# x laid out by channels, constants in one DMA, layer 0's K by chunks, half of y stored by channels

**Profiler page.** The page is one execution under the profiler, slowest core; times in us unless marked ns, Lnnn a source line. Parts: engine busy times, 40 slices in busy tenths (PEclk is TensorE's granted clock), DMA queues, the critical chain, the costliest instruction groups (busy, mean ns, idle before and its releaser), DMA issues.

```text
span 2178.8 us, 35572 instructions; the slowest of 8 cores (2173.4 to 2178.8 us)
## 1 busy us (share of the span) xinstructions
PE 2085.4 (96%) x12154; PEld 1031.5 (47%) x12380; DVE 1027.7 (47%) x2125; ACT 754.4 (35%) x1511; POOL 220.7 (10%) x420
## 2 busy tenths in 40 slices
PE   3999999999999999999999999999999999999998
PEld 2554444444454444444445544444444544444445
DVE  2387666221248785521136867532023877652112
ACT  3344425320235432531043442443023454263102
POOL 1001110111101000111100100011110100000100
PEclk7999999999999999999999999999999999999999
DMA  9649795888535654599834844578983484345512
GB/s 179 125 110 159 113 174 87 142 148 149 100 68 130 124 91 84 85 155 155 137 56 98 171 84 87 87 115 144 149 131 49 121 151 70 68 78 87 93 34 78
DMA packets 75951, 243.17 MB, mean 112 GB/s; under 512 B 10240, under 2 KB 11776, under 8 KB 75776
## 3 DMA queue, kind: packets, MB, share of 16 engines
q0 software_dynamic: 59904, 213.02, 57.5%
q1 hardware_dynamic: 15872, 27.85, 4.2%
HBM read 422.31 MB, written 12.65 MB: 200 GB/s over the span
## 4 chain that ended last, share of the span: by engine, by line
PE 80%; DVE 8%; issue 6%; DMA 3%; ACT 2%; DVEq 0%; POOL 0%; SPq 0%; ACTq 0%; POOLq 0%
PE psum L618 80%; DVE s_C L1205 2%; DMA s_arena<-x 1%; DMA s_wslot<-w_ada 1%; DVE s_ftiles L1205 1%; DVE s_p0t L1205 1%; DMA s_wslot<-w_in 1%; DVE s_arena L1212 1%; DVE s_C L1208 1%; DVE s_vw_ext L1205 0%; ACT s_arena L954 0%; ACT s_u_fm L954 0%; DVE s_arena L1208 0%; DVEq L93 0%; ACT L954 0%
## 5 line engine op out<-in xcount | busy, mean ns | idle before, releaser
L618 PE MATMUL psum<-s_u_fm,s_wslot 128*128 128x512 bf16 x4237 | 976.9, 380 | 26.8 <-DMA s_wslot<-w_in 11.5
L618 PEld LDWEIGHTS psum<-s_u_fm,s_wslot 128*128 128x128 bf16 x4352 | 418.7, 98 | 505.2 <-issue 34.2
L618 PE MATMUL psum<-s_arena,s_wslot 128*128 128x512 bf16 x1994 | 474.4, 379 | 3.2
L618 PEld LDWEIGHTS psum<-s_arena,s_wslot 128*128 128x128 bf16 x2048 | 199.4, 98 | 238.0 <-issue 1.9
L1208 DVE SCALAR_TENSOR_TENSOR s_x_fm<-psum,s_modfm,s_x_fm 128x512 f32<-128x512 f32 x128 | 95.7, 750 | 399.5 <-PE psum L618 399.5
L954 ACT ACTIVATE s_ftiles<-psum 128x512 f32<-128x512 f32 x224 | 133.7, 597 | 376.0 <-PE psum L618 375.9
L954 ACT ACTIVATE s_tmpb<-psum 128x512 bf16<-128x512 f32 x256 | 151.7, 596 | 269.2 <-PE psum L618 268.2
L618 PE MATMUL psum<-s_wslot,s_u_fm 128*128 128x512 bf16 x992 | 229.0, 379 | 1.7
L954 ACT ACTIVATE s_ftiles<-s_x_fm 128x512 bf16<-128x512 f32 x108 | 63.5, 622 | 302.1 <-DVE s_x_fm L1208 302.1
L954 ACT ACTIVATE s_arena<-psum 128x512 bf16<-128x512 f32 x144 | 83.7, 593 | 198.3 <-PE psum L618 198.1
L618 PEld LDWEIGHTS psum<-s_wslot,s_u_fm 128*128 128x128 bf16 x1024 | 98.2, 98 | 108.3
(11 more groups left out here) (142 smaller groups left out, 1730.4 us busy)
## 6 DMA issues: line engine op xcount, KB each, us to landing
s_wslot<-w_in POOLq DMA_DIRECT2D x104, 512.0 KB, 9.2
s_wslot<-w_ff POOLq DMA_DIRECT2D x104, 512.0 KB, 7.7
s_wslot<-w_ada POOLq DMA_DIRECT2D x96, 512.0 KB, 11.4
s_wslot<-poolm POOLq DMA_DIRECT2D x36, 512.0 KB, 5.4
s_wslot<-w_branch POOLq DMA_DIRECT2D x24, 512.0 KB, 9.4
s_arena<-w_ff POOLq DMA_DIRECT2D x24, 512.0 KB, 15.6
c_out<-s_Cout SPq DMA_DIRECT2D x32, 258.0 KB, 8.5
s_wslot<-w_out POOLq DMA_DIRECT2D x16, 512.0 KB, 6.8
```

Of the source, the lines that this page charges most:

```text
L618: return t_.matmul(out, lhsT=lhsT, rhs=rhs, start=start, stop=stop)
```

**Timings so far.**

| what | value |
|---|---|
| time, median of 3 | 2179.95 us (2179.18 to 2181.14) |
| profiled execution: its span | 2178.8 us, core 4 |
| spans of the 8 cores | 2173.4 to 2178.8 us |
| PE busy | 2085.4 us, 96% |
| DVE, ACT, POOL busy | 47%, 35%, 10% |
| PE's part of the chain that ended last | 80% |
| weight queue q0 | 213.02 MB, 57.5% of 16 engines |
| hardware queue q1 | 27.85 MB, 4.2% |
| PE busy in 20 to 30, 30 to 40, 40 to 50 us | 2.92, 1.70, 1.19 us |
| PE busy in 100 to 150 us | 49.23 us |
| PE busy in 2100 to 2140, 2140 to 2160 us | 39.77, 19.89 us |

**Reference program.**

```python
def trunk_layer(x, cond, ...):
    mod = (jax.nn.silu(cond) @ w_ada + b_ada)[:, None, :]
    sh1, sc1, gt1, sh2, sc2, gt2 = jnp.split(mod, 6, axis=-1)
    u = rmsnorm(x, g_norm1) * (1 + sc1) + sh1
    proj = u @ w_in                        # q, k, v, gates and others
    ...                                    
    x = x + gt1 * (merged @ w_out)
    u2 = rmsnorm(x, g_norm2) * (1 + sc2) + sh2
    x = x + gt2 * (jnp.square(jax.nn.relu(u2 @ w_ff1)) @ w_ff2)
    return x, ...

y_prompt = rmsnorm(xc, g_final)
y_sample = rmsnorm(xs, g_final)
```

**Patch.** x comes by channels straight into `x_fm` in eight loads, each 2 chunks by 512 tokens, and `x_tile` goes. Nine constants come in one load behind the fourth of x. GpSimd queues weights without a wait for x. In layer 0 the K matmuls of six tiles run by chunks between the pieces of the modulation, both halves interleaved, and q runs whole ahead of the gates. The first half's y is made by VectorE by channels and stored so; the host lays out x and turns this half of y. Cut to its core:

```diff
-            for t in range(2):
-                q.wait_ge(x_ld[t].pre(0))
             load_to(("ada", 0, 3, 1))
...
-            for t in range(NT):
-                if t == 4:
-                    for p in range(2):
-                        q.wait_ge(LOADS[NUM["ada", 0, 3, p]][3])
-                s_.dma_start(out=x_tm[t], in_=x_in[tok(t), :]).then_inc(x_ld[t].sem, 16)
-                if t == 3:
-                    for dst, src in ((masks[:].rearrange("p a b -> p (a b)"), masks_in), (keep[:], keep_in),
...
+            for i in range(8):
+                h, c = i // 4, i % 4 * 2
+                s_.dma_start(out=x_fm[:, c:c + 2, half(h)], in_=x_in[h, :, c * 512:c * 512 + 1024].rearrange("p (c t) -> p c t", c=2)).then_inc(x_ld[i].sem, 16)
+                if i == 3:
+                    s_.dma_start(out=consts_sb[:], in_=consts_in).then_inc(consts.sem, 16)
+            q.wait_ge(LOADS[NUM["q", 0, 1]][3])
...
-            for i in range(8):
-                x_tile(i)
-            mean_square(0, 0, 0)
-            q.wait_ge(a_sc.pre(0))
-            for k, (ng, p) in enumerate(ADA0):
+            def ada0(k):
+                ng, p = ADA0[k]
...
+            def k_head(tiles, chunks):
+
+                for kc in chunks:
+                    for i in tiles:
+                        n, h = i % 4, i // 4
+                        wv, ld = weight("k", 0, n // 2)
+                        q.wait_ge(ld)
+                        q.wait_ge(a_u.at(0, u_place(0, 0, h, kc)))
+                        ps = tile(("kf", 0, i), ev(0, "kf", i)) if kc == 0 else bank("kf", 0, i)
+                        m = mm(ps, wv[:, kc, n % 2 * 128:n % 2 * 128 + 128], u_fm[:, kc, half(h)], kc == 0, kc == KC - 1)
+                        if kc == KC - 1:
+                            m.then_inc(p_kf.sem, 1)
...
+            mean_square(0, 0, 0)
+            q.wait_ge(a_sc.pre(0))
+            ada0(0)
+            ada0(1)
+            k_head(range(4), (0, 1))
+            mean_square(0, 0, 1)
+            ada0(2)
+            ada0(3)
+            k_head(range(4), (2, 3))
+            k_head((4, 5), range(4))
+            for k in (4, 6):
+                ada0(k)
+                ada0(k + 1)
+                k_head(range(6), (k, k + 1))
...
+                if l == 0:
+                    proj_fm(0, "kf", ("k", 0), p_kf, (6, 7))
+                    proj_fm(0, "q", ("q", 0), p_q, range(8))
+                    gates(0)
+                    proj_tm(0, "v", ("v", 0), p_v, None, range(4))
...
-                        else:
-                            mean_square_by_tokens(0)
-                    if i > 13 and l == depth - 1:
-                        for k in range(8) if i == 14 else range(8, 12):
+                        mean_square(l + 1, 0, 0)
+                    if i == 15 and l == depth - 1:
+                        for k in range(4):
                             y_tile(k)
...
+            def y_by_channels(c):
+                q.wait_ge(a_rs.at(depth, 0))
+                q.wait_ge(p_ff1.at(depth - 1, 63))
+                q.wait_ge(d_xf.at(depth - 1, c * 2 if c < 4 else 4 + c))
+                stt(y_fm[:, c, :], x_fm[:, c, half(0)], gfin[:, c:c + 1], rs_t[0], ALU.mult, ALU.mult).then_inc(d_yf.sem, 1)
...
+            for c in range(0, KC, 2):
+                q.wait_ge(d_yf.pre(c + 1))
+                s_.dma_start(out=yfm_out[:, c * 512:c * 512 + 1024].rearrange("p (c t) -> p c t", c=2), in_=y_fm[:, c:c + 2, :]).then_inc(y_st.sem, 16)
```

More of the change, by code:

```diff
@@ L67 @@
 POOL, POOLCOLS = _pool_plan()
+CONST = {}
+NCONST = 0
+for _name, _n in (("keep", 4), ("gn", DEPTH * 2 * KC), ("bada", DEPTH * 48), ("ident", 128), ("masks", 256), ("minit", DEPTH * 32),
+                  ("pscale", DEPTH * 4), ("gsgu", DEPTH * 4), ("gfin", KC)):
+    CONST[_name] = slice(NCONST, NCONST + _n)
+    NCONST += _n
 class Sig:
@@ L153, in build_program @@
     w_ff2 = din("w_ff2", [DEPTH, 16, 128, HALF])
-    gfin_in = din("gfin", [128, KC])
-    y_out = dout("y", [T, D])
+    yfm_out = dout("yfm", [128, KC * 512])
+    y_out = dout("y", [512, D])
     c_out = dout("c_out", [DEPTH, 4, 2, 128, 4 * 129])
@@ L169, in build_program @@
         p0t = sb("p0t", [128, 2, NT, 512], BF16)
-        ident = sb("ident", [128, 128])
+        consts_sb = sb("consts", [128, NCONST])
+        ident, keep, gfin = (consts_sb[:, CONST[n]] for n in ("ident", "keep", "gfin"))
+        masks = consts_sb[:, CONST["masks"]].rearrange("p (a b) -> p a b", a=2)
+        minit = consts_sb[:, CONST["minit"]].rearrange("p (a b c) -> p a b c", a=DEPTH, b=4)
+        gn = consts_sb[:, CONST["gn"]].rearrange("p (a b c) -> p a b c", a=DEPTH, b=2)
+        bada = consts_sb[:, CONST["bada"]].rearrange("p (a b) -> p a b", a=DEPTH)
+        pscale = consts_sb[:, CONST["pscale"]].rearrange("p (a b) -> p a b", a=DEPTH)
+        gsgu = consts_sb[:, CONST["gsgu"]].rearrange("p (a b) -> p a b", a=DEPTH)
         ident_bf = sb("ident_bf", [128, 128], BF16)
-        masks = sb("masks", [128, 2, 128])
         ones_mean_bf = sb("ones_mean_bf", [128, 128], BF16)
@@ L244, in build_program @@
         merged = arena[:, 5 * 4096:7 * 4096].rearrange("p (c t) -> p c t", c=8)
-        x_tm = [arena[:, i * 2048:(i + 1) * 2048].bitcast(F32) for i in range(NT)]
-        u_flat = u_fm[:].rearrange("p c t -> p (c t)")
-        y_tm = [u_flat[:, i * 2048:(i + 1) * 2048].bitcast(F32) for i in range(4)] + x_tm[0:4]
+        y_fm = u_fm[:].rearrange("p c t -> p (c t)").bitcast(F32).rearrange("p (c t) -> p c t", c=KC)
+        y_tm = [arena[:, i * 2048:(i + 1) * 2048].bitcast(F32) for i in range(4)]
         hff_lo = arena[:, 0:4 * 4096].rearrange("p (c t) -> p c t", c=16)
@@ L292, in build_program @@
                 ("kt", 3), ("v", 5), ("v", 7), ("kt", 5), ("kt", 7)]
+        D_EV0, A_EV0 = ([(st, i + k) for st, i in (("kf", 0), ("kf", 2), ("kf", 4), ("kf", 6), ("q", 0), ("q", 2), ("q", 4), ("q", 6), ("v", 0),
+                                                   ("v", 2), ("kt", 0), ("kt", 2), ("v", 4), ("v", 6), ("kt", 4), ("kt", 6))] for k in range(2))
+        D_EV0 += D_EV[16:]
         A_EV += [("xp", i) for i in (1, 3, 5, 7)]
@@ L295, in build_program @@
         A_EV += [("ya", i) for i in range(8)] + [("yc", i) for i in (1, 3, 5, 7)]
+        A_EV0 += A_EV[16:]
         consts = sig("consts", step=16)
-        ident_ld, cond_ld = sig("ident_ld", step=16), sig("cond_ld", step=16)
-        x_ld = [sig(f"x_ld{i}", step=16) for i in range(NT)]
+        cond_ld = sig("cond_ld", step=16)
+        x_ld = [sig(f"x_ld{i}", step=16) for i in range(8)]
         w_ld = [sig(f"w_ld{i}", step=16) for i in range(NSLOT + 6)]
@@ L323, in build_program @@
         d_init = sig("d_init")
-        d_ev = sig("d_ev", per=len(D_EV), head=4)
-        d_x1 = sig("d_x1")
+        d_ev = sig("d_ev", per=len(D_EV))
+        d_yf = sig("d_yf")
         d_mod, d_mod0 = sig("d_mod"), sig("d_mod0")
@@ L350, in build_program @@
         a_sc = sig("a_sc")
-        a_ev = sig("a_ev", per=len(A_EV), head=4)
-        a_x1 = sig("a_x1")
+        a_ev = sig("a_ev", per=len(A_EV))
         a_sq = sig("a_sq", per=32)
@@ L368, in ev, with u_place, x_loaded @@
         def ev(l, stage, i):
-            return d_ev.at(l, D_EV.index((stage, i))) if (stage, i) in D_EV else a_ev.at(l, A_EV.index((stage, i)))
-        YT = [(t, cg) for t in range(4) for cg in range(2)] + [(t, cg) for cg in range(2) for t in range(4, 8)]
+            d_order, a_order = (D_EV, A_EV) if l else (D_EV0, A_EV0)
+            return d_ev.at(l, d_order.index((stage, i))) if (stage, i) in d_order else a_ev.at(l, a_order.index((stage, i)))
+        HEAD = [(0, 0), (0, 1)] + [(h, c) for h in range(2) for c in range(4) if h or c > 1]
+        HEAD += [(h, c + k) for c in (4, 6) for h in range(2) for k in range(2)]
+        def u_place(l, w, h, c):
+            return w * 16 + (HEAD.index((h, c)) if l == 0 and w == 0 else h * 8 + c)
+        def x_loaded(h, c):
+            return x_ld[h * 4 + c // 2].pre(0)
+        YT = [(t, cg) for cg in range(2) for t in range(4, 8)]
         def ev_tail(i):
             return (d_ev, a_ev)[i % 2].at(depth, i // 2)
-        def ev_head(i):
-            return (d_ev, a_ev)[i % 2].pre(i // 2) if i < 8 else (d_x1, a_x1)[i % 2].pre(i // 2 - 4)
         def h_idx(s):
@@ L441, in build_program, with assign @@
         turn = [0, 0]
-        def assign(key, *blocks, low=False):
+        def assign(key, *blocks, low=False, bank=None):
             ORDER.append((key, blocks))
-            if low:
+            if bank is not None:
+                BANK[key] = bank
+            elif low:
                 BANK[key] = 4 + turn[1] % 4
@@ L468, in assign_ada @@
             assign(("ada", l, ng), ("ada", l, ng, 0), ("ada", l, ng, 1))
-        for i in range(8):
-            assign(("x", i))
-        assign(("ms", 0, 0, 0))
+        for h in range(2):
+            assign(("ms", 0, 0, h))
         ADA0 = [(w + k // 2, k % 2) for k in range(4) for w in (0, 2)]
-        for ng, p in ADA0:
```

(223 more changed lines are left out.)

69 lines of the change are left out of this document (20 added, 49 removed).

**After the run.** New time over old: 1.0027, so close to no change.

The changed kernel took 2185.55 us (median of 11; 2179.95 before). The ratio is 1.0027, 95% interval 1.0018 to 1.0037: 5.9 us slower, where 2171.0 had been forecast. The ratio leaves out the executions in which the cores of a die ran longer at a lower granted clock, and so the 5.9 us are not the difference of the two medians. The profiled execution spans 2181.3 us on its slowest core, 6.

What follows compares the result with a forecast made beforehand. It took the first 100 us, waiting for DMA, and the last 45, with TensorE busy, as the places that change: 2179.95 - 8.3 (end) - 0.7 (head) gives about 2171; predicted 2171.0 us, range 2156 to 2178.

Steps and rivals of the forecast that it cites:

- The tail: Last 45 us: eight of sixteen y tiles leave TensorE, their replacement work fits VectorE's slack; -8.3 us.
- x lands last: Head: x, at a small DMA share, lands near 53 us; six of eight modulation pieces wait; head +2 us.
- The rounds: Head, after x lands: three serial rounds of modulation pieces, norms and matmuls, 6 to 8 us each; K ends near 76.
- the 112 matmuls that are left and the gates take 29 us: Head, after K's head: K's last, q, four of v and the gates take 29 us, ending at about 105.
- x somewhat earlier: Head: if x lands somewhat earlier than with the last weights, the head gives -3 us.
- risk that was named: Head: x lands after 58 us, each round costs 9 us, the head loses 10 us; 2182 us in all.
- The range's low end: Head: x gets half the engines, the last modulation piece sets the head, which gains 14 us; 2157 in all.

Runs made afterwards that it cites:

- the end of the change alone: The kernel before with only the first half of y made by channels, eight y tiles fewer on TensorE: ratio 0.9971 to the kernel before.

**Why the prediction was wrong.**

**The tail.** The forecast was that eight of sixteen y tiles would leave TensorE's busy end and give 8.3 us. In the trace they give 8.5 us (16.5 to 8.0 us of matmuls, no new wait). With the end of the change alone the kernel's ratio was 0.9971 (0.996 to 0.9983), 6.3 us faster, and 8.3 us lies within that interval (3.7 to 8.7 us). This step was right.

**x lands last.** The forecast was that x, in a queue that gets a small share beside the casting weight queue, would land near 53 us and hold up six of the eight modulation pieces. It landed near 52 to 53: x and the constants moved at 0.075 MB/us while the weight queue took 68% of the engines, and the piece that waited started at 55.6 us. The time of landing was right, with some luck: 15.1 MB at the forecast's 0.33 MB/us are 46 us, not the 50 that it wrote; the trace has 10.05 MB read from 4 to 36 us (2.41 and twice 3.82), 0.31 MB/us, or 48 us for the 15.1. Landing last is also the main cause of the measured slowdown. The whole head of the change (what it does to the first 110 us) cost 12.2 us (5.9 slower in all, 6.3 faster by the end alone). With the weights held back until x had landed, and nothing else changed, the kernel was 13.5 us faster than the changed one (ratio to the kernel before 0.9965, 0.995 to 0.998), as much as the whole loss within the noise of 3 to 4 us. The Trainium skill, "DMA: Bandwidth & Descriptors", section "Queues, rings and completion order", says that each DMA engine takes turns between the queues it has work for, a packet at a time. The trace is in line with it: 1178 packets of x's queue to 1042 of the weights' in 32 us, about one for one, while a packet of x wrote about 2 KB and one of weights about 3.7 KB from twice as many bytes read.

**The rounds.** The forecast was three rounds in series of 6 to 8 us, K's head ending near 76. They took 9.2, 8.3 and 8.4 us (pieces at 55.6, 64.7 and 73.0), and K's chunks ended near 81. The mechanism was right, the term 5 us short: 2.6 us passed between 53 us and the first round, in which x's last squares were made and summed, and the rounds took the rest. They are avoidable: with pieces 4 to 7 computed ahead of K's chunks 2 to 7 the kernel was 7.8 us faster than the changed one.

**The step that failed** is "the 112 matmuls that are left and the gates take 29 us", to end at about 105. They took 32.4, from 81 to 113.4. The sum put the wait for q's weights at nothing, as if they would be there, and gave no reason. They were issued at 81.5 us, because their slot was that of K's first weights and GpSimd issues its loads in order; the DMA engines stood still from 56 to 80 us, TensorE waited 3.8 us, and q restarted at the lower clock (0.42 us a matmul until 93.7 us). With nothing changed but the plan of the slots, so that q's weights went to a slot that was free at 57.6 us, the same work took 26 us (81.4 to 107.5) and the kernel was 6.8 us faster than the changed one. It took less than 29 because those held 2.5 us of lower clock, from the old kernel's first K tiles, that did not occur behind K's chunks here. The change itself held this: K's tiles are listed ahead of the third modulation piece, and the slots follow the list.

**The "x somewhat earlier" term.** The forecast had +2 us for the head with x landing last and -3 us with x somewhat earlier, and weighed them into -0.7. The head was +12.2. In the trace the same work was done 11.0 us later than before (113.4 for 102.4): 2.6 were in the case of x landing last as forecast, 5 are the rounds and what precedes them, and 3.4 q's weights; the rest is between these single profiles and the medians. Of the risk that was named, x landing after 58 us did not happen, and rounds of 9 us each nearly did (26 us for the three). The wait for q's weights was not named. The range's low end, x with half of the engines, was not met: x's queue had 31.7% of them.

**What the change could give.** With the weights held back until x had landed and q's weights in a slot freed earlier, both at once, the ratio is 0.994 (0.9921 to 0.996). That is 6.8 us below the end of the change alone, where the two intervals just touch, so the new head most likely beats the old one once those two are mended. All three mended together were not tried. The late weights of q cost more on some cores than on others: the gates start at 99.2 to 105.8 us over the eight cores of the changed kernel, and at 97.9 to 100.1 with the plan of the slots mended alone. On the four cores with the latest gates (104.7 to 105.8) TensorE waited 3.8 to 4.3 us for them and q then took 16.5 to 16.8 us; on the other four it waited 2.0 to 2.5 us and q took 14.0 to 15.7. Why the wait differs from core to core was read from one profile each, and is not settled.

**What to carry to other kernels.**

Before transfers are put side by side, ask which of them the in-order engine needs first: total bytes were the same, and x as the last to land cost 13.5 us. When work is reordered, derive the buffer plan from the new order as well, and follow each load back to the buffer it waits for; one buffer freed late holds up every load behind it in an in-order queue. Where an in-order engine alternates between feeding a chain and using its result, put all the feeding steps whose inputs are there in front.

**What the runs showed of the hardware.**

With the weights held back, the same x and constants were down before 21.8 us; beside the weights the last of them came near 53. A wait of 3.8 us ahead of q was followed by 5.5 us of matmuls 0.42 to 0.43 us apart, the clock's lower level (granted clock 0.50 from 88 to 92 us); without the wait 82 matmuls took 19.1 us, 0.23 us each. Some 13 matmuls at 0.2 us more are 2.6 us, so the wait cost about 6 us, an estimate. On the core that waited 2.0 us, 63 matmuls of q took 14.0 us behind the wait, 0.22 us each, at a granted clock of 1.00. The Trainium skill, "TensorE: Matmul & The Clock Gate", section "Wait — 56ns, not 53.3ns?", gives 426.7 ns from start to start for 512 columns at the lower level and 215.7 at the upper; the weight loads 0.42 to 0.43 us apart and 31 matmuls in 6.85 us agree.
